# Square sums for the RMS norms: from TensorE products with ones to ScalarE's accumulator, over tiles loaded by transposing DMAs

**Profiler page.** How to read it: one execution, slowest core, us unless ns; L and a number is a source line. 1 busy time by engine, 2 the same in 40 slices (tenths; PEclk the granted TensorE clock), 3 DMA queues, 4 the chain that set the end, 5 groups by cost and what they waited for, 6 DMA issues and landing times.

```text
span 3353.1 us, 53793 instructions; the slowest of 8 cores (3314.2 to 3353.1 us)
## 1 busy us (share of the span) xinstructions
PE 3153.2 (94%) x18471; PEld 1509.0 (45%) x18816; DVE 1562.3 (47%) x2460; ACT 957.3 (29%) x1258; POOL 1162.5 (35%) x857
## 2 busy tenths in 40 slices
PE   7999979999889858999999999999999999999998
PEld 3444544555445423444444444444444444444443
DVE  2333745665778753344343434433443434344333
ACT  1112756777667621111111111111111111111110
POOL 2545300000556503433424424434334244244230
PEclk9999989999999979999999999999999999999999
DMA  9778699878766428434434343344344344443431
GB/s 164 127 139 177 155 194 224 212 185 212 193 172 174 143 60 218 134 108 167 136 119 149 114 162 132 101 176 138 104 167 138 116 161 129 139 143 99 172 118 63
DMA packets 366279, 497.45 MB, mean 148 GB/s; under 512 B 170304, under 2 KB 292160, under 8 KB 363584
## 3 DMA queue, kind: packets, MB, share of 16 engines
q1 hardware_dynamic: 239072, 389.11, 37.0%
q0 software_dynamic: 59360, 88.09, 14.6%
q10 hardware_dynamic: 67584, 16.79, 2.9%
HBM read 441.47 MB, written 101.71 MB: 162 GB/s over the span
## 4 chain that ended last, share of the span: by engine, by line
PE 79%; DMA 11%; DVE 4%; issue 3%; SPq 2%; ACT 1%; POOL 0%; DVEq 0%; POOLq 0%; ACTq 0%
PE ps L810 31%; PE ps L822 18%; PE ps L847 13%; PE ps L796 7%; PE ps L905 4%; PE ps L844 3%; DMA a_win<-wgu 3%; PE ps L875 3%; DMA a_Vt<-vs 3%; DMA c_wr<-wgu 2%; DMA a_win<-w_in 1%; SPq L1402 1%; DMA ys<-a_yst 1%; DVE a_acc L1226 1%; DVE a_PT L1216 1%
## 5 line engine op out<-in xcount | busy, mean ns | idle before, releaser
L847 PE MATMUL ps<-a_xT,a_win 128*128 128x512 bf16 (+1 forms) x2694 | 630.0, 375 | 48.5 <-DMA a_xT<-xt 15.2
L810 PE MATMUL ps<-c_x1T,a_win 128*128 128x512 bf16 x2751 | 629.9, 382 | 43.7 <-DMA a_win<-wgu 27.7
L810 PE MATMUL ps<-c_x1T,c_wr 128*128 128x512 bf16 x2754 | 625.2, 380 | 19.3 <-DMA c_wr<-wgu 15.8
L1095 DVE TENSOR_TENSOR c_hTlo<-ps,c_sg 128x512 bf16<-128x512 f32 x320 | 221.3, 692 | 788.1 <-PE ps L810 770.8
L948 ACT ACTIVATE c_sg<-ps 128x512 f32<-128x512 f32 x352 | 210.3, 597 | 1304.1 <-PE ps L810 1304.1
L982 ACT ACTIVATE a_PT<-ps 128x1024 bf16<-128x1024 f32 x384 | 392.3, 1025 | 216.1 <-PE ps L875 212.6
L810 PEld LDWEIGHTS ps<-c_x1T,a_win 128*128 128x128 bf16 x2816 | 276.0, 98 | 378.7 <-issue 54.2
L810 PEld LDWEIGHTS ps<-c_x1T,c_wr 128*128 128x128 bf16 x2816 | 275.2, 98 | 350.2 <-issue 23.2
L847 PEld LDWEIGHTS ps<-a_xT,a_win 128*128 128x128 bf16 x2816 | 252.7, 99 | 313.5 <-issue 67.5
L1301 POOL TENSOR_TENSOR c_sc<-c_sc,mhalf 128x1 f32<-128x1 f32 x128 | 78.9, 616 | 864.1 <-DVE c_sc L1022 863.4
L1216 DVE TENSOR_TENSOR a_PT<-a_PT,a_et 128x1024 bf16<-128x1024 bf16 x384 | 300.3, 791 | 144.9 <-ACT a_PT L982 140.2
(11 more groups left out here) (125 smaller groups left out, 3004.5 us busy)
## 6 DMA issues: line engine op xcount, KB each, us to landing
a_win<-wgu SPq DMA_DIRECT2D x176, 512.0 KB, 3.8
c_wr<-wgu SPq DMA_DIRECT2D x176, 512.0 KB, 3.8
a_Vt<-vs SPq DMA_DIRECT2D x256, 192.0 KB, 4.4
yo<-c_ob POOLq DMA_DIRECT2D x64, 512.0 KB, 4.0
a_xT<-xt POOLq DMA_DIRECT2D x27, 1024.0 KB, 15.4
a_Kp<-ks SPq DMA_DIRECT2D x16, 1024.0 KB, 11.6
vs<-a_vst SPq DMA_DIRECT2D x80, 192.0 KB, 6.4
a_Vt<-vs SPq DMA_DIRECT2D x64, 240.0 KB, 6.2
```

What stands on the lines that cost most here:

```text
L810: mm = e.matmul(pp[u][:, g, :], lhsT=wr[gi % 4][:, g, k, :], rhs=x1T[:, k, :], start=k == 0, stop=k == 7)
L847: mm = e.matmul(bank(b)[:, 0:nt], lhsT=win[:, cb, k, j * 128:(j + 1) * 128], rhs=xs[:, k, lo:lo + nt], start=k == 0, stop=k == 7, skip_gro ...
L1095: e.tensor_tensor(out=hT(f), in0=pp[u][:, 1, :], in1=sg[f % 2][:], op=ALU.mult).then_inc(s_hT, 1)
```

**Starting point.**

| | before |
|---|---|
| time, median of 3 runs | 3365.41 us (3354.08 to 3369.31) |
| profiled execution: its own time | 3354.95 us |
| its span, slowest core (all cores) | 3353.1 us (3314.2 to 3353.1) |
| TensorE matmul busy | 3153.2 us, 94% |
| VectorE, ScalarE, GpSimd busy | 47%, 29%, 35% |
| mean granted TensorE clock | 0.980 to 0.984 of full speed |
| chain that ended last, by engine | TensorE 79%, DMA 11%, VectorE 4%, issue 3% |

**Task.**

```python
def _rmsnorm(x, g):
    xf = x.astype(jnp.float32)
    y = xf * lax.rsqrt(jnp.mean(jnp.square(xf), axis=-1, keepdims=True) + LN_EPS) * g
    return y.astype(x.dtype)

def _layer(x, ...):
    p = x @ w_in                                     # q | k | v | u | gate_b | gate_c, 512 columns each
    attn = _mixed_dilated_attention(q, k, v)         # three windows and dilations, 8 heads of 64
    conv = gate_b * conv3(gate_c * u)                # depthwise, width 3
    mix = jnp.concatenate([_rmsnorm(attn, g_attn), _rmsnorm(conv, g_conv)], axis=-1) @ w_o
    x = _layernorm(ALPHA * x + mix, ln1_g, ln1_b)
    ffn = (jax.nn.silu(x @ w_gate) * (x @ w_up)) @ w_down      # D_FF = 2816
    return _layernorm(ALPHA * x + ffn, ln2_g, ln2_b)
```

**Modification.** The squares are no longer taken of A and Y with the channels in the partitions. Eight transposing DMAs per tile, issued by ScalarE one for each f from f = 2 (for the first tile by SyncE, with its loads), bring A and Y in a second time with tokens in the partitions. ScalarE squares them in place, 512 channels of 128 tokens at a time, and its accumulator writes the sum over the channels. The products with ones, their PSUM pair and GpSimd's and VectorE's squares are gone. The sums are ready at f = 11 and the mixing moves from f = 9, 13, 17 to f = 13, 16, 19.

```diff
@@ Plan2
-                    if f == 4:
-                        tl.append(("sq", tb + 1))
-                    if f == 6:
+                    if 2 <= f < 10:
+                        tl.append(("tm", tb + 1, f - 2))
+                    if f in (6, 7, 10, 11):
+                        tl.append(("sq", tb + 1, (6, 7, 10, 11).index(f)))
+                    if f == 11:
                         self.ssq(tb + 1)
-                    if f in (9, 13):
-                        self.mix_late(tb + 1, (f - 9) // 4)
-                    if f == 13:
+                    if f in (13, 16):
+                        self.mix_late(tb + 1, (f - 13) // 3)
+                    if f == 16:
                         tl.append(("xl2", tb + 1, 3))
-                    if f == 17:
+                    if f == 19:
                         self.mix_late(tb + 1, 2)
@@ TensorE
-                if t[0] == "ssq":
...
-                    for tt in range(4):
-                        for ab, q in ((0, sqA), (1, sqB)):
-                            for j in range(4):
-                                mm = e.matmul(pp[u][:, 0, tt * 2 + ab:tt * 2 + ab + 1], lhsT=q[:, j, tt * 128:(tt + 1) * 128], rhs=ones[:, 0:1], start=j == 0, stop=j == 3)
-                    mm.then_inc(s_ssq, 1)
@@ ScalarE
+                elif t[0] == "tm":
+                    tb, q = t[1:]
+                    g0 = tb * 512
+                    w.wait_ge(s_sq, 8 * tb)
...
+                    src, tm, s_tm = ((ats, tmA, s_tmA), (ys, tmB, s_tmB))[q // 4]
+                    j = q % 4
+                    e.dma_start_transpose(out=tm[:, :, j * 128:(j + 1) * 128], in_=src[j, :, g0:g0 + 512]).then_inc(s_tm, 16)
                 elif t[0] == "sq":
-                    e.activation(out=sqA[:], in_=A2[:], func=AF.Square).then_inc(s_sqA, 1)
+                    tb, part = t[1:]
...
+                    w.wait_ge((s_tmA, s_tmB)[ab], 64 * (tb + 1))
+                    for tt in range(2 * (part % 2), 2 * (part % 2) + 2):
+                        q = 2 * tt + ab
+                        e.activation(out=tm[:, tt, :], in_=tm[:, tt, :], func=AF.Square, accum_out=ssum[tb % 2][:, q:q + 1]).then_inc(s_sq, 1)
@@ VectorE
-                elif t[0] == "sq" and t[1] == 0:
-                    e.tensor_tensor(out=sqB[:], in0=Y2[:], in1=Y2[:], op=ALU.mult).then_inc(s_sqB, 1)
                 elif t[0] == "ssq":
-                    w.wait_ge(s_ssq, tb + 1)
+                    w.wait_ge(s_sq, 8 * (tb + 1))
-                    e.tensor_scalar(out=rs[tb % 2][:], in0=pp[u][:, 0, 0:8], scalar1=ALPHA * ALPHA / 512.0, scalar2=LN_EPS * ALPHA * ALPHA, op0=ALU.mult, op1=ALU.add).then_inc(s_rsv, 1)
+                    e.tensor_scalar(out=rs[tb % 2][:], in0=ssum[tb % 2][:], scalar1=ALPHA * ALPHA / 512.0, scalar2=LN_EPS * ALPHA * ALPHA, op0=ALU.mult, op1=ALU.add).then_inc(s_rsv, 1)
@@ GpSimd
-                elif t[0] == "sq" and t[1] > 0:
-                    e.tensor_tensor(out=sqB[:], in0=Y2[:], in1=Y2[:], op=ALU.mult).then_inc(s_sqB, 1)
@@ SyncE
-                    w.wait_ge(s_sqA, tb)
-                    w.wait_ge(s_sqB, tb)
...
+                    qkv_done(w)
                 e.dma_start(out=A2[:], in_=ats[:, :, g0:g0 + 512].rearrange("j p n -> p j n")).then_inc(s_a2, 16)
                 e.dma_start(out=Y2[:], in_=ys[:, :, g0:g0 + 512].rearrange("j p n -> p j n")).then_inc(s_y2, 16)
+                if tb == 0:
+                    for src, tm, s_tm in ((ats, tmA, s_tmA), (ys, tmB, s_tmB)):
+                        for j in range(4):
+                            e.dma_start_transpose(out=tm[:, :, j * 128:(j + 1) * 128], in_=src[j, :, 0:512]).then_inc(s_tm, 16)
```

More of the change, by code:

```diff
@@ L190, in proj_steps @@
                     self.tl.append(("p2", ("xl2", 0, 2)))
-                    self.tl.append(("p2", ("sq", 0)))
+                    for part in range(4):
+                        self.tl.append(("p2", ("sq", 0, part)))
                 if k == 6 and i >= 2:
@@ L405, in ssq @@
     def ssq(self, tb):
-        self.take("ssq", tb)
         self.tl.append(("ssq", tb))
@@ L427, in build @@
         tl = self.tl
-        self.early = [("al", 0), ("xl2", 0, 0), ("xl2", 0, 1), ("xl2", 0, 2), ("sq", 0)]
-        self.take("ssq", 0, pair=3)
+        self.early = [("al", 0), ("xl2", 0, 0), ("xl2", 0, 1), ("xl2", 0, 2)] + [("sq", 0, part) for part in range(4)]
         self.lead.append((LEAD, ("done1",)))
@@ L572, in build_nc @@
     lnc = place(end1, "lnc", [128, 16], F32)
-    ones = place(end1, "ones", [128, 2], BF16)
+    ssum = ring(end1, "ssum", 2, [8], F32)
     mhalf = place(end1, "mhalf", [128, 8], F32)
@@ L630, in build_nc @@
     x2c, = over(("st0", "st0"), row("x2c"))
-    sqA, sqB = over(("st4", "a_vst"), ("sqA", [128, 4, 512], BF16), ("sqB", [128, 4, 512], BF16))
+    tmA, tmB = over(("st4", "a_vst"), ("tmA", [128, 4, 512], BF16), ("tmB", [128, 4, 512], BF16))
     zb, = over(("a_gcs", "a_gcs"), row("zb"))
@@ L702, in build_nc @@
     s_ln, s_rec, s_at = sem("ln_done"), sem("rec_done"), sem("At_done")
-    s_sqA, s_sqB = sem("sqA_done"), sem("sqB_done")
-    s_ssq, s_rsv, s_rs = sem("ssq_done"), sem("ms_done"), sem("rs_done")
+    s_tmA, s_tmB, s_sq = sem("A_by_token"), sem("Y_by_token"), sem("square_sums")
+    s_rsv, s_rs = sem("ms_done"), sem("rs_done")
     s_mmx, s_mxd, s_mxz = sem("mix_mm"), sem("mix_first"), sem("mix_z")
@@ L761, in pair_free @@
             w.wait_ge(s_dz, P2.dn_n[key[1:] + (1,)])
-        elif key[0] == "ssq":
-            w.wait_ge(s_rsv, key[1] + 1)
         elif key[0] == "mix":
@@ L771, in tokens @@
             def tokens(t):
-                if t[0] == "ssq":
[L773 to L779, removed]
-                    for tt in range(4):
-                        for ab, q in ((0, sqA), (1, sqB)):
-                            for j in range(4):
-                                mm = e.matmul(pp[u][:, 0, tt * 2 + ab:tt * 2 + ab + 1], lhsT=q[:, j, tt * 128:(tt + 1) * 128], rhs=ones[:, 0:1], start=j == 0, stop=j == 3)
-                    mm.then_inc(s_ssq, 1)
-                elif t[0] == "mix":
+                if t[0] == "mix":
                     tb, tt, half = t[1:]
@@ L917, in tokens @@
                     w.wait_ge(s_cv, 5 * len(P1.cv))
-                elif t[0] == "sq":
[L919 to L924, removed]
-                    e.activation(out=sqA[:], in_=A2[:], func=AF.Square).then_inc(s_sqA, 1)
+                elif t[0] == "tm":
+                    tb, q = t[1:]
+                    g0 = tb * 512
+                    w.wait_ge(s_sq, 8 * tb)
+                    w.wait_ge(s_ats, 16 * len(UNITS))
+                    for i in range(NYST):
+                        w.wait_ge(s_yst[i], 16 * len([1 for s, u in P1.y_slot.values() if s == i]))
+                    src, tm, s_tm = ((ats, tmA, s_tmA), (ys, tmB, s_tmB))[q // 4]
+                    j = q % 4
+                    e.dma_start_transpose(out=tm[:, :, j * 128:(j + 1) * 128], in_=src[j, :, g0:g0 + 512]).then_inc(s_tm, 16)
+                elif t[0] == "sq":
+                    tb, part = t[1:]
+                    if tb >= 2:
+                        w.wait_ge(s_rsv, tb - 1)
+                    ab = part // 2
+                    tm = (tmA, tmB)[ab]
+                    w.wait_ge((s_tmA, s_tmB)[ab], 64 * (tb + 1))
+                    for tt in range(2 * (part % 2), 2 * (part % 2) + 2):
+                        q = 2 * tt + ab
+                        e.activation(out=tm[:, tt, :], in_=tm[:, tt, :], func=AF.Square, accum_out=ssum[tb % 2][:, q:q + 1]).then_inc(s_sq, 1)
                 elif t[0] == "cast":
@@ L1027, in _ @@
                 e.memset(v_ones(i), 1.0).then_inc(s_init, 1)
-            e.memset(ones[:], 1.0).then_inc(s_init, 1)
             e.memset(mhalf[:], -0.5).then_inc(s_init, 1)
@@ L1034, in tokens @@
                     w.wait_ge(s_cv, 5 * len(P1.cv))
-                elif t[0] == "sq" and t[1] == 0:
-                    w.wait_ge(s_y2, 16)
-                    qkv_done(w)
-                    e.tensor_tensor(out=sqB[:], in0=Y2[:], in1=Y2[:], op=ALU.mult).then_inc(s_sqB, 1)
                 elif t[0] == "ssq":
                     tb = t[1]
-                    key = ("ssq", tb)
-                    u = P2.pair[key]
-                    w.wait_ge(s_ssq, tb + 1)
+                    w.wait_ge(s_sq, 8 * (tb + 1))
                     if tb >= 2:
                         w.wait_ge(s_mxz, 8 * (tb - 1))
-                    e.tensor_scalar(out=rs[tb % 2][:], in0=pp[u][:, 0, 0:8], scalar1=ALPHA * ALPHA / 512.0, scalar2=LN_EPS * ALPHA * ALPHA, op0=ALU.mult, op1=ALU.add).then_inc(s_rsv, 1)
+                    e.tensor_scalar(out=rs[tb % 2][:], in0=ssum[tb % 2][:], scalar1=ALPHA * ALPHA / 512.0, scalar2=LN_EPS * ALPHA * ALPHA, op0=ALU.mult, op1=ALU.add).then_inc(s_rsv, 1)
                 elif t[0] == "mix":
@@ L1287, in tokens @@
                     e.dma_start(out=dst, in_=w_down_d[256 * k:256 * (k + 1), :].rearrange("(f p) n -> p f n", p=128)).then_inc(s_wd[k], 16)
-                elif t[0] == "sq" and t[1] > 0:
```

(6 more changed lines are left out.)

**Estimate beforehand.** TensorE was taken to bound the kernel in the feed-forward stage. 3365 us less 14 for dropped products plus 34 for delayed weights gave 3385, a little less if transposes slip between weight packets: 3383 us predicted, range 3346 to 3425.

**Outcome.** New time over old: 1.0201, so slower.

| | before | after |
|---|---|---|
| time | 3366.17 us (median, 3354.08 to 3369.31) | 3425.45 and 3426.86 us |
| ratio to before | 1 | 1.0201, 95% interval 1.0161 to 1.0241 |
| span, slowest core (all cores) | 3353.1 us (3314.2 to 3353.1) | 3425.3 us (3378.1 to 3425.3) |
| mean granted clock by core | 0.980 to 0.984 | 0.969 to 0.976 |
| TensorE busy, slowest core | 3153.2 us | 3166.6 us |

The kernel became slower by 2.0%, about 68 us. (Two more executions, with one die at a visibly lower clock throughout, are left out of the ratio.)

The account below looks back on a forecast made before the run.

Parts of the forecast that it names:

- The gain from dropping the products with ones, 14 us: Feed-forward gate stage: removing 32 products per tile from the chain saves 0.86 us a tile over 16 tiles, about 14 us.
- The engine time of the transposes, 97 us: DMA engines: 128 added transposing loads, 16.8 MB, take 97 us of all engines together, 0.76 us each.
- The delay of the late weights, 2.3 us a tile: Around the sixth gate tile: three or four transposes push the late weight load back by 2.3 us per tile.
- The clock behind a longer wait, a few tenths of a microsecond a tile: TensorE after the longer weight stall: lower clock costs a few tenths more per tile, with the delay 34 to 40 us.
- The step that failed: Gate stage: Y transposes cost nothing, 4.3 us landing suffices for squares, four PSUM pairs cover about three gate tiles.
- The other rivals: Posed with the experiments: ScalarE's squares or later mixing cost the time, ratio near 1.02 or 3390 to 3430 us; no chance given.
- SyncE's eight issues in the attention stage, a few us: Attention stage: eight issues put into SyncE's queue may cost a few microseconds once.

**Why the prediction missed.**

The forecast was a loss of about 18 us, 3383 us with a range up to 3425; the kernel took 3425.45 and 3426.86 us, a loss of about 68 us. The direction held, and so did the mechanism that the forecast was built on: the transposing DMAs hold up the gate weights that queue behind the loads of A, Y and x. Of what the transposes cost, that is less than half. With all of them left out but those of the first tile, and everything else of the change in place, the kernel took 0.9973 of the time of before; with them it took 1.0201. They cost 77 us, and that is the main cause. The same transposes issued four gate tiles later, with the squares and the mixing behind them, gave back 43 us of it. The forecast had 34 to 40 us for them, half of what they cost: it left out the first gate stage and most of the lower clock.

- **The gain from dropping the products with ones, 14 us.** Without transposes the kernel is 9 us faster than before (the interval allows -1 to 19), and TensorE's busy time, median of the eight cores, is 3157.8 us against 3172.5 us, so 14.7 us less. This step held, as far as the interval tells.
- **The engine time of the transposes, 97 us.** It held: the queue's share went from 2.9 to 5.8%, and 2.9% of a span of 3425 us is 99 us, here for the 120 transposes of tiles 1 to 15.
- **The delay of the late weights, 2.3 us a tile.** It held for fourteen tiles: TensorE's waits for weights behind the first stage went from 21.5 to 55.0 us, median of the cores, 33.5 / 14 = 2.4 us a tile.
- **The clock behind a longer wait, a few tenths of a microsecond a tile.** Too small, the second miss of the forecast. TensorE's busy time for the same instructions is 3180.8 us with the transposes and 3157.8 us without them, median of the cores: 23 us, where the forecast had at most 6 in all. With the transposes of tile 1 alone it is 3164.8 us, so some 7 us of the 23 belong to the first stage and 16 to the fourteen others, 1.1 us a tile. The granted clock shows both: 0.94 before and 0.79 after in the window from 1250 to 1330 us of core 1, 1.00 and 0.99 over the stages behind it.
- **The step that failed: that the transposes for Y cost nothing, that a landing of 4.3 us is short enough for the squares, and that four PSUM pairs cover a late Silu (ScalarE's step, without which a pair of banks does not come free).** The 4.3 us were those of the kernel's other transposes, of `x1`, at other places (6.9 us at the longest behind the first stage, on core 0), and the one stage that was read closely was a late one. In the fourteen later stages the step came out all the same: the transposes of A landed after 13.1 us at the median (all tiles) and ScalarE waited for them in nearly every tile, up to 6.9 us, but those of Y landed after 3.1 us, and in the profile no core's TensorE waited for PSUM. In the first gate stage the down weights come in too; there the transposes of Y land after 25.5 us, ScalarE stands at the square that needs them for 22.87 us with the Silus behind it, and TensorE stops for 17.18 us (core 1), on all cores for 5 to 17 us. This stage alone, with the transposes of one tile, costs 30 to 35 us, give or take 15 to 18: 1.0077 with only these transposes kept against 0.9973 with none, and 1.0072 with all of them four gate tiles later against 0.9984 when those of this tile are dropped there. The sum had given it no term of its own.
- **The other rivals.** That the later mixing costs the time: moving it alone gave 0.9993 (0.9972 to 1.0014): no cost. That ScalarE's small squares with their accumulator cost it: they are all in the run at 0.9973, so no cost either.
- **SyncE's eight issues in the attention stage, a few us.** Not to be told from the spread of the cores: the first gate product starts between 1214 and 1239 us before (median 1223) and between 1222 and 1249 us after (1228), and with the mixing moved alone, which has no such issues, between 1218 and 1244 us (1232).

The account of the 77 us, as medians over the cores of the profiles with and without the transposes: 33 us of waits for weights behind the first stage, 5 us of such waits in it, 13 us for PSUM there, and 23 us more of TensorE time, at a lower clock, 74 us together. The spans of these two profiles differ by 68 us at the median core, so the account closes to some 10 us and no better.

How the 30 to 35 us of the first stage divide between ScalarE's wait for Y, its long issues (7.94 and 10.23 us on core 1) and the clock was not tried apart; with plain loads in their place ScalarE still waits 7.4 us at the square that needs Y (core 1), its issues take 0.33 us each, and TensorE does not wait for PSUM.

**What to carry to other kernels.**

Added DMA traffic is priced by where it meets other traffic: the same transposes cost 43 us more at one place in the gate stage than four gate tiles later. Look for the fullest stage, here the first with its one-time loads, and not for the typical one; the transposes of Y landed there after 25.5 us on core 1, against 3.1 us at the median of all tiles. An engine that runs in order and waits for such a transfer holds up all that stands behind it, here the Silus that free TensorE's PSUM. More room between a transfer and the work that waits for it should help there; no run here tried it.

**What the runs showed of the hardware.**

- Loads of the same bytes at the same place cost twice the engine time when they transpose (2.9% of the span against 1.4%), and landed later: the loads of A took 13.1 us at the median where plain ones took 7.3 us. Those of Y, which were issued later, landed after 3.1 and 2.8 us. The Trainium skill, "DMA: Bandwidth & Descriptors", section "Queues, rings and completion order", states that an engine goes round its queues packet by packet. If the packets that the profile counts are packets in that sense, those of 241 bytes beside the larger ones of the other queues (0.50 MB in 2094 packets beside 2.16 MB in 1119 in the first gate stage) would make the transposes late. The order seen agrees; no run varied the packet size with all else kept, so this cause is not shown.
- In the first gate stage 0.50 MB of transposes took 23.3% of the engines over 28 us, 6.5 us, which is 1.7 us for each 128 KB, against 0.76 us over the whole span of before. A price per transfer from a mean over the span was half of that in a full stretch.
- Issuing a transpose took ScalarE's queue about 1.2 to 1.4 us at the median, a plain load 0.33 us. In the first gate stage, with the DMA engines nearly full, the longest of a core took 9.0 to 12.4 us.
